# Weights of token-half matmuls 64 bytes further on in their slot, and two splits and the x sums in another place

### What does this kernel compute?

```python
for i in range(DEPTH):
    ...
    h = _ffn_half(h, norm_g[i, 0], m[:, 0], m[:, 1], m[:, 2], ffn_w_in[i, 0], ffn_w_out[i, 0])
    u = _modnorm(h, norm_g[i, 1], m[:, 3], m[:, 4])
    if ctx_used:
        hc = _ffn_half(hc, norm_g[i, 0], mc[0], mc[1], mc[2], ffn_w_in[i, 0], ffn_w_out[i, 0])
        uc = _modnorm(hc, norm_g[i, 1], mc[3], mc[4])
    if kind == 0:
        y = _fourier_mixer(u, fnet_w_out[j])
        yc = _fourier_mixer(uc, fnet_w_out[j]) if not last else None
    elif kind == 1:
        y, yc = _retention_mixer(u, uc, ret_w_in[j], ret_w_out[j], ret_decay_logit[j], rope, not last)
    ...
    h = h + m[:, 5] * y
    h = _ffn_half(h, norm_g[i, 2], m[:, 6], m[:, 7], m[:, 8], ffn_w_in[i, 1], ffn_w_out[i, 1])
```

### Which lines change?

`halves_start` names the units whose weights are read only with one token half at a time: those of the query and gate projections (`both`), of the last pair of a skewed projection, of the first turn of a projection that begins by halves (`skew_head`), and of the first pair behind the Fourier stage (`half_first`). In these, `w_hi` and `w_lo` are written and read 16 floats (64 bytes) further on in the slot. In the skewed tail the two matmuls that sum the squares of the first six tiles of x move behind the next block of context matmuls, next to those of the last two tiles. In the Fourier stage the two units of the next projection are split after the last tiles instead of among tiles 5 to 8.

```diff
-SHIFT, ROOM = 48, 64
+SHIFT, W_SHIFT, ROOM = 48, 16, 64
...
-        def unit_at(g, cols):
-
-            at = SHIFT if g.mode == "tokens" and cols <= KT_MAX * UCOLS else 0
+        def halves_start(g, it, u):
+
+            by_half = (g.more.get("both") or g.skew and it_is_second(it) and u >= g.units // 2
+                       or g.more.get("skew_head") and it_is_first(it)
+                       or g.more.get("half_first") and it_is_first(it) and g.order(it)[u][0] == 0)
+            return W_SHIFT if by_half else 0
+
+        def unit_at(g, cols, it, u):
+
+            at = SHIFT if g.mode == "tokens" and cols <= KT_MAX * UCOLS else halves_start(g, it, u)
             return slice(at, at + cols)
+
+        def weight_cols(g, it, u, k, b):
+
+            at = halves_start(g, it, u) + k * UCOLS + b * P
+            return slice(at, at + P)
...
-            act.activation(w_hi[:, slot, unit_at(g, cols)], raw[:, raw_slot, 0:cols], ACT.Copy).then_inc(hi_ready, 1)
+            act.activation(w_hi[:, slot, unit_at(g, cols, it, u)], raw[:, raw_slot, 0:cols], ACT.Copy).then_inc(hi_ready, 1)
...
-            slot, cols = u % RING, slice(k * UCOLS + b * P, k * UCOLS + b * P + P)
+            slot, cols = u % RING, weight_cols(g, it, u, k, b)
...
             sums = {"sum": t["sum"] + 3}
-            pe_half_sums(pe, sums, n, 0, 0)
             for u, k0, kt in last_two:
...
                     if u == g.units - 2:
                         if b == 0:
+                            pe_half_sums(pe, sums, n, 0, 0)
                             pe_half_sums(pe, sums, n, 0, 1)
                         else:
                             pe_half_spread(pe, n, 0)
...
-                elif j in (5, 7):
-                    split_hi(act, nxt, t, 0, RING - 2 + (j - 5) // 2)
+                elif j >= 14:
+                    split_hi(act, nxt, t, 0, RING - 2 + j - 14)
...
-                elif j in (6, 8):
-                    split_lo(dve, nxt, t, 0, RING - 2 + (j - 6) // 2)
...
+            for u in (RING - 2, RING - 1):
+                split_lo(dve, nxt, t, 0, u)
```

More of the change, by code:

```diff
@@ L732, in split_lo @@
             cols = kt * g.widths[pair]
-            at = unit_at(g, cols)
+            at = unit_at(g, cols, it, u)
             raw_slot, _ = raw_at(g, it, u)
@@ L1211, in pe_tokens_unit @@
             slot, width = u % RING, g.widths[pair]
-            base = unit_at(g, kt * width).start
+            base = unit_at(g, kt * width, it, u).start
             in_bank = 512 // width
@@ L1286, in pe_skew_head @@
                             for b in range(2):
-                                at = k * UCOLS + b * P
+                                cols = weight_cols(g, 0, u, k, b)
                                 out = ps[:, first_bank(g, 0, pair) + b, tok]
-                                pe.matmul(out, w_hi[:, (u + pair) % RING, at:at + P], hi, start=i == 0, stop=False,
+                                pe.matmul(out, w_hi[:, (u + pair) % RING, cols], hi, start=i == 0, stop=False,
                                           skip_group_check=True)
-                                pe.matmul(out, w_lo[:, (u + pair) % RING, at:at + P], hi, start=False, stop=False,
+                                pe.matmul(out, w_lo[:, (u + pair) % RING, cols], hi, start=False, stop=False,
                                           skip_group_check=True)
@@ L1295, in pe_skew_head @@
                             for b in range(2):
-                                at = k * UCOLS + b * P
+                                cols = weight_cols(g, 0, u, k, b)
                                 ins = pe.matmul(ps[:, first_bank(g, 0, pair) + b, tok],
-                                                w_hi[:, (u + pair) % RING, at:at + P], lo, start=False,
+                                                w_hi[:, (u + pair) % RING, cols], lo, start=False,
                                                 stop=k0 + k == DT - 1, skip_group_check=True)
@@ L1323, in pe_skew_block @@
         def pe_skew_block(pe, g, u, b, k0, k, s):
-            slot, cols = u % RING, slice(k * UCOLS + b * P, k * UCOLS + b * P + P)
+            slot, cols = u % RING, weight_cols(g, 1, u, k, b)
             hi, lo = [x[:, token_half(s)] for x in operand(g, k0 + k)]
```

### What does the profiler show before the change?

The page is one execution under the profiler, slowest core; times in us unless marked ns, Lnnn a source line. Parts: engine busy times, 40 slices in busy tenths (PEclk is TensorE's granted clock), DMA queues, the critical chain, the costliest instruction groups (busy, mean ns, idle before and its releaser), DMA issues. The chain is left out here.

```text
span 2767.9 us, 45423 instructions
## 1 busy us (share of the span) xinstructions
PE 2690.8 (97%) x18884; PEld 2464.0 (89%) x18884; DVE 1690.1 (61%) x2116; ACT 1143.8 (41%) x1464; POOL 0.9 (0%) x13
## 2 busy tenths in 40 slices
PE   7999999999999999999999999999999999999998
PEld 5878898878889888899998999999989999997998
DVE  5774655777325753444447655765876666587764
ACT  5222234522224222225245544544554454455543
POOL 0000000000000000000000000000000000000000
PEclk9999999999999999999999999999999999999999
DMA  8653631466323663544222566566526656662553
GB/s 271 207 182 118 188 114 55 144 186 187 95 93 105 195 193 124 177 130 141 86 84 93 187 192 189 165 209 191 161 66 196 193 169 192 189 175 84 167 179 126
DMA packets 377437, 428.86 MB, mean 155 GB/s; under 512 B 14016, under 2 KB 359488, under 8 KB 377152
## 3 DMA queue, kind: packets, MB, share of 16 engines
q1 hardware_dynamic: 376416, 424.79, 49.7%
q10 hardware_dynamic: 864, 1.80, 0.2%
HBM read 425.49 MB, written 1.05 MB: 154 GB/s over the span
## 5 line engine op out<-in xcount | busy, mean ns | idle before, releaser
L736 DVE TENSOR_TENSOR w_lo<-raw,w_hi 128x1024 fp32r<-128x1024 f32 (+1 forms) x672 | 799.7, 1198 | 811.6 <-ACT w_hi L727 804.5
L727 ACT ACTIVATE w_hi<-raw 128x1024 fp32r<-128x1024 f32 (+1 forms) x672 | 691.1, 1036 | 1025.0 <-PE ps L1195 846.9
L1193 PE MATMUL ps<-u_hi,w_hi 128*128 128x256 f32 (+1 forms) x3168 | 1002.0, 316 | 10.3 <-DVE tmp L1137 5.1
L1195 PE MATMUL ps<-u_hi,w_lo 128*128 128x256 f32 (+1 forms) x3168 | 995.7, 314 | 0.0
L1194 PE MATMUL ps<-u_lo,w_hi 128*128 128x256 f32 (+1 forms) x3168 | 995.6, 314 | 0.0
L1193 PEld LDWEIGHTS ps<-u_hi,w_hi 128*128 128x128 f32 x3168 | 598.6, 189 | 62.2 <-issue 15.6
L1195 PEld LDWEIGHTS ps<-u_hi,w_lo 128*128 128x128 f32 x3168 | 595.6, 188 | 40.0
L1194 PEld LDWEIGHTS ps<-u_lo,w_hi 128*128 128x128 f32 x3168 | 595.8, 188 | 39.6
L1193 PE MATMUL ps<-g_hi,w_hi 128*128 128x256 f32 (+1 forms) x1276 | 399.1, 313 | 0.0
L1195 PE MATMUL ps<-g_hi,w_lo 128*128 128x256 f32 (+1 forms) x1276 | 398.7, 312 | 0.0
L1194 PE MATMUL ps<-g_lo,w_hi 128*128 128x256 f32 (+1 forms) x1276 | 398.7, 312 | 0.0
(11 more groups left out here) (298 smaller groups left out, 2802.1 us busy)
## 6 DMA issues: line engine op xcount, KB each, us to landing
raw<-in_ffn_w_in SPq DMA_DIRECT2D x176, 512.0 KB, 4.5
raw<-in_w_mod SPq DMA_DIRECT2D x128, 512.0 KB, 4.4
raw<-in_ff_w_gate SPq DMA_DIRECT2D x88, 512.0 KB, 4.4
raw<-in_ff_w_up SPq DMA_DIRECT2D x88, 512.0 KB, 4.3
raw<-in_ffn_w_out SPq DMA_DIRECT2D x64, 512.0 KB, 3.4
raw<-in_ff_w_down SPq DMA_DIRECT2D x64, 512.0 KB, 3.5
raw<-in_ret_w_in SPq DMA_DIRECT2D x48, 512.0 KB, 3.6
raw<-in_w_in SPq DMA_DIRECT2D x36, 512.0 KB, 3.8
```

The costliest lines, as they stand in the source:

```text
L727: act.activation(w_hi[:, slot, unit_at(g, cols)], raw[:, raw_slot, 0:cols], ACT.Copy).then_inc(hi_ready, 1)
L736: dve.tensor_tensor(w_lo[:, slot, at], raw[:, raw_slot, 0:cols], w_hi[:, slot, at].bitcast(f32), ALU.subtract).then_inc(lo_ready, 1)
L1193: pe.matmul(out, w_hi[:, slot, cols], hi, start=first, stop=False, **check)
L1195: return pe.matmul(out, w_lo[:, slot, cols], hi, start=False, stop=last, **check)
```

### What were the times without the change?

| | |
|---|---|
| time, median of 3 runs | 2782.99 us (2782.95 to 2783.01) |
| profiled execution: own time, span | 2769.7 us, 2767.9 us |
| TensorE matmul busy | 2690.8 us (97%), 18884 instructions |
| TensorE weight loads busy | 2464.0 us (89%) |
| VectorE busy | 1690.1 us (61%) |
| ScalarE busy | 1143.8 us (41%) |
| granted TensorE clock, mean | 0.994 |

### What was predicted before the run?

The prediction took TensorE, busy 97% of the span, as the bound, and summed 4.7 (pace) + 1.4 + 0.8 (sums) + 0.6 (Fourier stage) = 7.5 us, for 2775.5 us, range 2768.5 to 2779.5.

### Faster or slower?

The edit hardly moved the run time (-0.36%).

The kernel after takes 2764.69 us (median of 16 runs, 2753.82 to 2776.89); the kernel before, in 16 runs, 2778.45 us (2763.42 to 2786.16). The ratio is 0.9964, 95% interval 0.9946 to 0.9981: faster by 10.0 us, with 5.3 to 15.0 us in the interval (the two medians alone lie 13.8 us apart). The profiled execution of after has a span of 2762.3 us, 5.6 us less than that of before, with about as much TensorE time (2688.8 us busy, 97%).

The account below looks back on a forecast made before the run.

Parts of the forecast that it names:

- The distance: Token-half matmuls: operand 48 floats ahead of weights, or weights 16 ahead of operand, are the same distance modulo 64 floats.
- pace term: Tails, heads, Fourier head, query and gate: 2136 matmuls each take 0.0022 us less, 4.7 us in all.
- the reference of 0.118 us: Start-to-start pace in a projection with operand 48 floats in and weights at 0: 15 starts in 1.77 us.
- The Fourier stage: Without two splits between its tiles it gives back at most 2.4 us of matmul waits for VectorE; 0.6 us taken.
- the rest of the chain stays: Fourier stage: the reason given for taking 0.6 us of the at most 2.4 us of waits for VectorE.
- The sums: Four tails: summing together removes the early sums' wait, 1.4 us, and one interruption of the stream in each, 0.8 us.
- The saving of one interruption in each tail: Four tails: summing together removes one interruption of the matmul stream in each, estimated at 0.2 us, 0.8 us in all.
- The splits behind the last tile: Fourier stage: needed only after the 11.5 us of the Fourier head's 96 matmuls, so they cost nothing.
- The range: Whole kernel: 2768.5 to 2779.5 us around 2775.5 us; faster by over 0.2% 0.64, within 0.2% 0.31, slower 0.05.
- The way to slower: Token-half matmuls: a worse distance, 0.125 us each, adds 10.7 us, less 2.8 us, for 2791 us; slower by over 0.2% 0.05.

### Why was the prediction right in direction and wrong in size?

**The main cause.** The change is faster by 10.0 us (ratio 0.9964, 0.9946 to 0.9981) because of two parts, which together shorten the touched stages of the trace by 10.3 us (one by one 7.4 and 4.2 us; most of the difference lies in the heads, whose matmuls got a slower good pace in the kernel after). Moving the weights by 64 bytes speeds up the 2136 token-half matmuls from 0.120 us to 0.118 or 0.113 us, measured from start to start: with the shift alone the touched stages are 7.4 us shorter in the trace (2774.19 us, ratio 0.9983, 0.9956 to 1.0010). Taking the two weight splits out of the Fourier stage ends stalls of TensorE there: with only the splits and the sums moved the stages are 4.2 us shorter, the Fourier stage alone 3.2 us (2772.35 us, ratio 0.9981, 0.9952 to 1.0009). Neither part is clear of noise in the time of the whole kernel; the stage lengths show them. The two causes are those that were forecast; the terms of the sum were mis-sized, that of the Fourier stage most, and the height it was subtracted from was off.

**The distance (held).** The prediction took it that only the distance between weights and operand modulo 64 floats counts, which no row showed then. With weights and operand both 48 floats in, the long up projections of the second stack slowed from 111.5 or 115.3 us to 117.1 us, and with the operand 64 floats in and the weights at 0 to 117.15 us, each at 0.120 us a matmul (one of the eight took 116.32 us). With the token-half weights 32 floats in, the query ran at 0.120 us on average as well. So weights 16 floats ahead (this change) or operand 48 floats ahead are good, and distances of 0, 32 and 64 floats are not; no other distance was measured. The Trainium skill, TensorE: Matmul & The Clock Gate, "Step-by-step: what each phase is for", says that TensorE has two independent read ports to SBUF, so that loading the next weights takes no read bandwidth from the running matmul. Here the pace depends on where the two operands stand to each other: the same matmuls with the same weight loads go from 0.120 to 0.118 or 0.113 us by a shift of 64 bytes. On this the measurement decides; whether it is the two reads that hinder each other, and where in the chip, no run here shows.

**The size of the pace term (too small: 4.7 us predicted, 6.5 us measured).** The step that failed is the reference of 0.118 us, taken as what each of these matmuls would come to. It was read from one stretch of the trace before, a projection near its end, and there are two good paces: 0.118 and 0.113 us. The same trace held the other too (24 starts in 2.72 us, 0.113 us each, in an earlier up projection). In the three down tails after the change 405 of the 792 matmuls started within 0.002 us of 0.113 us behind the one before and 367 within 0.002 us of 0.118 us; in none of these stretches did 0.120 us last. Down tails, heads, Fourier head, query and gate went from 306.16 to 299.79 us together, 6.4 us less; the tail of the Fourier output projection adds 0.1 to 0.2 us (14.90 to 14.73 us with the shift alone). With the shift alone these stages and that tail came to 7.5 us, mostly as more of the heads' matmuls ran at 0.113 us; which of the two paces a stretch gets was not foreseen, and the size of this term is in part chance.

**The Fourier stage (too small: 0.6 us predicted, 3.0 us measured).** This is the term that was most off. The prediction bounded the gain by the 2.4 us in which the second product waits for VectorE, and took a quarter of it because "the rest of the chain stays". Both steps failed. The splits stand in the queues of VectorE and ScalarE right ahead of what TensorE waits for. Timeline of these two in the kernel before (start us, duration us, line):

```profile
425.16 1.22 DVE L736 TENSOR_TENSOR w_lo<-raw,w_hi 128x1024 fp32r<-128x1024 f32 x1
426.29 0.68 DVE L1892 TENSOR_TENSOR ab_lo<-ps,ab_hi 128x512 fp32r<-128x512 f32 x1
...
429.03 1.05 ACT L727 ACTIVATE w_hi<-raw 128x1024 fp32r<-128x1024 f32 x1
...
431.43 1.22 DVE L736 TENSOR_TENSOR w_lo<-raw,w_hi 128x1024 fp32r<-128x1024 f32 x1
432.57 0.68 DVE L1892 TENSOR_TENSOR ab_lo<-ps,ab_hi 128x512 fp32r<-128x512 f32 x1
```

and of TensorE at the same time, with the idle time before each matmul and what ended it:

```profile
427.03 0.39 PE L1831 MATMUL ps<-dft_hi,ab_hi 128*128 128x256 f32 x1 [0.77 <-DVE ab_lo L1892]
...
431.57 0.38 PE L1818 MATMUL ps<-dft_hi,u_hi 128*128 128x256 f32 x1 [0.74 <-DVE u_lo L1632]
...
433.31 0.38 PE L1831 MATMUL ps<-dft_hi,ab_hi 128*128 128x256 f32 x1 [0.77 <-DVE ab_lo L1892]
```

Behind each of VectorE's splits (1.22 us) comes the subtraction that ends a stall of 0.77 us; the stall of 0.74 us between them comes behind ScalarE's second split (1.05 us). Starts that lie far apart tell the whole price: among tiles 5 to 8 of the kernel before are gaps of 0.42, 1.04, 1.02 and 1.04 us between two starts where 0.12 us is usual, 3.04 us too much, and none of the four is in the trace after. The rows of waits show less, since a matmul is shown as busy for 0.28 us while the next could start 0.12 us behind it; the bound left out the 0.7 us wait of the first product, and held 0.9 us from the start of the stage that no split causes and that is still there after. The stage went from 41.05 to 38.01 us; with the shift alone it stayed at 41.18 us, with only the splits and sums moved it was 37.82 us.

**The sums (too large: 2.2 us predicted, 0.6 to 0.8 us measured).** The early sums waited 1.4 us for VectorE, all of it in one of the four tails, that of the Fourier output projection. Behind the next block they no longer wait for it, but the sums as a whole wait 0.6 us for ScalarE's squares. With only the splits and sums moved this tail was 0.8 us shorter, once a stretch at half the clock is taken off by estimate; with the weights shifted as well it took 14.15 us in a kernel in which it ran at the full clock, against 14.73 us with the weights shifted alone: 0.6 us. The saving of one interruption in each tail, estimated at 0.2 us, doesn't show: with only the splits and sums moved the three down tails took 102.58 us, before 102.56 us. In three of the five kernels with moved sums, the one after among them (granted clock 0.89 over this tail), a stretch of lower clock then cost the tail some 1.5 us (15.69 us after, against those 14.15 us), so that it took 15.7 to 15.8 us, longer than the 14.90 us of before; in two executions of before and in the one with the shift alone the tail had none. Whether the moved sums bring it on stays open; if they do, moving them lost time in those three.

**The splits behind the last tile (held).** They cost nothing that shows: with only the splits and sums moved the Fourier head took 11.50 us, as before, and the projection's next stretch 21.79 us in both.

**The range (too narrow, at the wrong height).** The prediction subtracted from 2782.99 us, whose three runs lay within 0.06 us, and named no scatter of the kernel, though the profiled execution already lay 13 us below those three. In 16 runs the unchanged kernel had a median of 2778.45 us and went from 2763.42 to 2786.16 us. One source of this scatter shows in the traces: each of the four feed-forward halves of the second stack runs its up projection in some 111 or 115 us and its down projection in 64.4 or 66.8 us, and in a second execution of the kernel before the third of the up projections had changed from 111.5 to 115.3 us, with nothing changed in the program. A half thus moves the time by some 6 us (111.5 and 64.4 us against 115.3 and 66.8 us), and the four by up to 24 us by estimate. So of the 10.8 us by which the forecast of 2775.5 us was off, 4.5 us is the height of the time before, 2.8 us the sum (7.5 predicted, 10.3 in the trace), and the rest lies within the interval of the ratio.

**The way to slower.** A new distance that is worse, 0.125 us a matmul, didn't come; the worst that any tried distance gave over a stretch was 0.120 us on average.

### What carries over to other kernels?

Where matmuls of 256 columns follow each other with a weight load each, read the distance from start to start, not the time of one, and compare stretches whose weights and moving operand stand differently to each other: here 64 bytes of offset were worth 2 to 6% of such a stretch. A piece of filler work that goes between tiles belongs where the queue that it delays isn't the one that feeds the bottleneck, and its price is read from the gaps between the bottleneck's starts, not from its share of waits. Three runs that agree to 0.06 us don't show how far executions of a kernel scatter; compare stage by stage in the traces, and stage lengths settled here what the ratio of whole times left open.

### What did the runs show that was not expected?

- A stretch of 256-column matmuls with a good distance holds one of two paces, 0.113 or 0.118 us, for up to a thousand matmuls, and the same program can show the other in the next execution (111.47 and 115.28 us for one projection). After an interruption the pace can be the other one. What chooses it stays open.
- At a bad distance (0 or 64 floats) there is one pace alone, 0.120 us, and at 0 floats the tails, the heads and the query repeat within 0.1 us from one execution to the next.
- At a distance of 32 floats the single steps of the query go from 0.117 to 0.124 us, and come to 0.120 us on average.
